# Query units between value units, own inputs in fp32, and the own recursion split anew over GpSimd and VectorE

## The diff under test

The query units leave their place behind the keys and stand between value units; the output gates move too. The products of the own inputs are fp32 matmuls of 32 rows each, with no parts and no block-diagonal copies. The matrices for them are turned in the last key unit. The key convolutions and their turns move into value units 0 and 1, with four buffers in place of two. GpSimd scans the first 16 pairs in the key stage. The own recursion has 8 steps on 10 chunks and then one join of the last chunk by the powers of lambda; GpSimd does it for pairs 0 to 25, VectorE for 26 to 31 inside value units 5 to 7 (counted from 0). VectorE's list is written along `VO_ORDER`, each `lo` behind the work of its unit.

```diff
-CHUNKS = STEPS - S0 + 1
+CHUNKS = STEPS - S0 + DSEQ // FR
...
-POOL_PAIRS, A_PAIRS = 16, 26
-VO_ORDER = [("v", 0), ("v", 1), ("v", 2), ("o", 0), ("v", 3), ("o", 1), ("v", 4), ("o", 2), ("v", 5), ("o", 3),
-            ("v", 6), ("v", 7), ("o", 4), ("o", 5), ("o", 6), ("o", 7)]
+A_PAIRS = 26
+CONV_BUFS = 4
+VO_ORDER = [("v", 0), ("v", 1), ("q", 0), ("q", 1), ("v", 2), ("q", 2), ("q", 3), ("v", 3), ("v", 4), ("o", 0),
+            ("o", 1), ("v", 5), ("o", 2), ("o", 3), ("v", 6), ("o", 4), ("o", 5), ("v", 7), ("o", 6), ("o", 7)]
 VO_LAST_V = VO_ORDER.index(("v", 7))
...
-    (10, 2, ("b", 6)), (10, 3, ("s", 6)), (11, 0, ("b", 7)), (11, 1, ("s", 7)))}
-SIDE_TURN = {task: i for i, task in enumerate(x for x in SIDE.values() if x[0] != "b")}
+    (10, 2, ("b", 6)), (10, 3, ("s", 6)), (11, 0, ("b", 7)), (11, 1, ("s", 7)),
+    (11, 2, ("m", 0)), (11, 3, ("m", 1)))}
+SIDE_TURN = {task: i for i, task in enumerate(x for x in SIDE.values() if x[0] in ("u", "own", "s"))}
...
-        def own_step(eng, after, t, pairs, su, tmp):
+        def own_step(eng, after, t, pairs, su):
+            first = 0 if t else 1
             n = pairs.stop - pairs.start
-            if t < FR:
-                shape = [P, 2, n, CHUNKS]
-                before = su[:, :, :, t - 1:OWN + FR:FR] if t else sst[:, :, pairs, S0 - 1:]
-                now = su[:, :, :, t:OWN + FR:FR]
-            else:
-                shape = [P, 2, n, 1]
-                before, now = su[:, :, :, OWN + t - 1:OWN + t], su[:, :, :, OWN + t:OWN + t + 1]
-                tmp = tmp[:, :, :, 0:1]
+            shape = [P, 2, n, CHUNKS - first]
+            before = su[:, :, :, t - 1:TO:FR] if t else sst[:, :, pairs, S0 - 1:]
+            now, tmp = su[:, :, :, t:TO - FR * first:FR], sst[:, :, pairs, 0:CHUNKS - first]
             lr, li = (lam1[:, r, :, pairs].unsqueeze(3).to_broadcast(shape) for r in range(2))
             after(eng.tensor_tensor(tmp, lr, before, ALU.mult))
             after(eng.tensor_tensor(now, now, tmp, ALU.add))
             after(eng.tensor_tensor(tmp, li, before[:, ::-1], ALU.mult))
             return eng.tensor_tensor(now, now, tmp, ALU.add)
+        def own_join(eng, after, pairs, su):
+            n = pairs.stop - pairs.start
+            shape = [P, 2, n, FR]
+            before, now, tmp = su[:, :, :, TO - FR - 1:TO - FR], su[:, :, :, TO - FR:], sst[:, :, pairs, 0:FR]
+            lr, li = (lbp[:, r, pairs, 1:].unsqueeze(1).to_broadcast(shape) for r in range(2))
+            after(eng.tensor_tensor(tmp, lr, before.to_broadcast(shape), ALU.mult))
+            after(eng.tensor_tensor(now, now, tmp, ALU.add))
+            after(eng.tensor_tensor(tmp, li, before[:, ::-1].to_broadcast(shape), ALU.mult))
+            eng.tensor_tensor(now[:, 0], now[:, 0], tmp[:, 0], ALU.subtract)
+            return eng.tensor_tensor(now[:, 1], now[:, 1], tmp[:, 1], ALU.add)
...
+            def turn_input_matrices(half):
+                pe.wait_ge(bdiag_ready, 2 * half + 2)
+                pe.wait_ge(bbt_ready, half) if half else pe.wait_ge(bwt_ready, BLOCKS)
+                for r in range(2):
+                    for q in range(4):
+                        m = pe.transpose(psum[:, 6 + r, P * q:P * (q + 1)],
+                                         bdiag[:, r, pairs_of(q), :], ident[:])
+                m.then_inc(bbt_done, 1)
...
             def own_inputs(k):
 
-                pe.wait_ge(bbt_lo_ready, 2)
-                pe.wait_ge(ud_lo_ready, k + 1)
+                pe.wait_ge(bbt_ready, 2)
 
                 pe.wait_ge(own_evac, k) if k else pe.wait_ge(conv_filled, H)
-                for r in range(2):
-                    out = psum[:, 1 + 6 * r, 0:BP * TO]
-                    for wp, rp in PARTS:
-                        m = pe.matmul(out, (bbt_hi, bbt_lo)[wp][:, r, k, :],
-                                      (ud_hi, ud_lo)[rp][k % 2][:].rearrange("p q t -> p (q t)"),
-                                      start=(wp == 0 and rp == 0), stop=(wp == 1))
-                m.then_inc(own_done, 1)
+                for q in range(BP):
+                    rows = slice(32 * q, 32 * q + 32)
+                    if q >= 2:
+                        pe.wait_ge(own_part, BP * k + q - 1)
+                    for r in range(2):
+                        first = TO * (2 * (q // 2) + r)
+                        m = pe.matmul(psum[:, 1 + 6 * (q % 2), first:first + TO], bbt[rows, r, k, :], u_own[rows, k, :],
+                                      start=True, stop=True)
+                    m.then_inc(own_part, 1)
...
+                    if (c, j, t) == (0, 0, 1):
+                        turn_stream_keys()
+                        turn_k(0)
+                        turn_k(1)
+                    elif (c, j) == (0, 0) and t > 1:
+                        turn_k(t)
+                    elif c == 0 and j in (1, 2):
+                        own_inputs(4 * (j - 1) + t)
+                    elif (c, j, t) == (0, 3, 1):
+                        turn_queries()
...
+                elif kind == "q":
+                    row_unit(n, psum[0:RQ, 6, :], xt, slice(TQ, T), 4 * j, j == 0, j == 3).then_inc(unit_done, 1)
                 else:
-                    if u == 0:
-                        pe.wait_ge(conv_filled, 8)
+                    if u == 4:
+                        pe.wait_ge(tail_ev, 1)
                     row_unit(n, psum[0:TO, 6 + c, :], xt, slice(T0, T), 4 * j, j == 0, j == 3).then_inc(unit_done, 1)
-                if (kind, u) == ("o", 2):
-                    pe.wait_ge(own_evac, BLOCKS)
-                    pe.wait_ge(conv_ready, 2 + 8)
+                if (kind, u) == ("o", 1):
+                    pe.wait_ge(conv_ready, CONV_BUFS + 8)
                     pe.wait_ge(conv_filled, 8)
                     for b in range(8):
                         m = pe.transpose(psum[0:2 * HIST, 1 + 6 * (b // 4), P * (b % 4):P * (b % 4 + 1)],
                                          conv_tail[:, b, :], ident[:])
                     m.then_inc(tail_done, 1)
-                elif (kind, u) == ("o", 3):
-                    pe.wait_ge(tail_ev, 1)
-                elif i == VO_LAST_V + 1:
+                elif (kind, u) == ("v", 7):
...
+                if (kind, u) == ("v", 0):
+                    for k in range(H):
+                        conv_fill(k)
+                    silu(0)
+                elif (kind, u) == ("v", 1):
+                    for k in range(4):
+                        own_input_evac(k)
+                    silu(1)
+                    silu(2)
+                elif (kind, u) == ("v", 2):
+                    silu(3)
+                    for k in range(4, 8):
+                        own_input_evac(k)
+                elif (kind, u) == ("q", 3):
+                    act.wait_ge(unit_done, n + 1)
+                    act.activation(q_row[:], psum[0:RQ, 6, :], ACT.Copy).then_inc(q_evac, 1)
+                elif (kind, u) == ("v", 3):
                     act.wait_ge(q_turned, 1)
                     for k in range(H, 2 * H):
                         conv_fill(k)
-                        if k > H:
-                            silu(k - 1)
-                if (kind, j) == ("v", 3):
-                    act.wait_ge(ones_ready, 1)
-                    for t in range(PT):
-                        act.wait_ge(v_tile, PT * c + t + 1)
-                        value_evac(t)
-                if i and n + 2 < U_GLU:
-                    hi(n + 2)
-                if (kind, j) == ("v", 3):
-                    act.wait_ge(unit_done, n + 1)
-                    value_evac(PT)
-                if (kind, u) == ("v", 1):
-                    silu(2 * H - 1)
-                    for k in range(4):
-                        own_input_evac(k)
-                elif (kind, u) == ("o", 0):
-                    for k in range(4, 8):
-                        own_input_evac(k)
-                if (kind, u) == ("v", 4):
-                    act.wait_ge(row_dve, 1)
-                    act.activation(r_x[:], r_x[:], ACT.Exp, scale=-1.0).then_inc(row_act, 1)
-                elif (kind, u) == ("o", 3):
-                    act.wait_ge(row_dve, 4)
-                    act.activation(r_g[:, SEQ:T], r_g[:, SEQ:T], ACT.Exp).then_inc(row_act, 1)
-                    act.dma_start(o["m_p"], r_m[:, SEQ - 1:SEQ]).then_inc(m_stored, 16)
-                    act.dma_start(o["m_s"], r_m[:, T - 1:T]).then_inc(m_stored, 16)
-                elif (kind, u) == ("o", 2):
-                    act.wait_ge(row_dve, 2)
-                    act.activation(r_z[:], r_y[:], ACT.Ln).then_inc(row_act, 1)
+                    silu(H)
+                    silu(H + 1)
+                elif (kind, u) == ("v", 4):
+                    silu(H + 2)
+                    silu(H + 3)
...
-            def own_u(k):
-                dve.wait_ge(ud_zero, 4)
-                if k >= 2:
-                    dve.wait_ge(own_done, k - 1)
-                for q in range(BP):
-                    rows = slice(32 * q, 32 * q + 32)
```

(190 more changed lines are left out.)

160 lines of the change are left out of this document (38 added, 122 removed).

## The program it belongs to

```python
proj = h @ p['w_in']                      # 2048 x 4104: q, k, v, output gate, 8 gates, u
qk, conv_new = causal_conv(proj[..., :o1], conv_buf, p['w_conv'], p['b_conv'])
# mLSTM: q, k after a convolution of 4 taps and silu; v, og straight from proj
# S5, per group: 16 inputs u, 64 complex states
bu = einsum('blgi,gpi->blgp', u, bb)      # complex
s[t] = lb * s[t-1] + bu[t]                # complex, elementwise
y = real(einsum('gip,blgp->blgi', c, s)) + d_skip * u
z = gelu(y); out_b = z * sigmoid(z @ w_glu + b_glu)
out_a = rmsnorm(mlstm(q, k, v, li, lf)) * g_mh * sigmoid(og)
x = x + rmsnorm(concatenate([out_a, out_b]) @ w_out)
x = x + rmsnorm((silu(hf @ w_gate) * (hf @ w_up)) @ w_down)   # hf = rmsnorm(x), d_ff 5632
```

## Baseline

| | |
|---|---|
| Median of 3 runs | 1037.2 us (1034.74 to 1043.46) |
| Profiled execution, slowest core (span) | 1034.4 us; cores 1016.7 to 1034.4 |
| Busy over the span | TensorE 899.8, VectorE 644.0, ScalarE 502.5, GpSimd 203.9 us |
| Busy in 260 to 480 us (11 stretches of 20 us added up) | TensorE 162.5, VectorE 155.3, GpSimd 127.3 us |
| Key units end; state outputs begin | 263.7 us; 477.5 us |
| DMA in 260 to 480 us | 0 to 135 GB/s per stretch, share 0.00 to 0.84 |

### One profiled run, no edit

How to read it: one execution, slowest core, us unless ns; L and a number is a source line. 1 busy time by engine, 2 the same in 40 slices (tenths; PEclk the granted TensorE clock), 3 DMA queues, 4 the chain that set the end, 5 groups by cost and what they waited for, 6 DMA issues and landing times.

```text
span 1034.4 us, 11564 instructions; the slowest of 8 cores (1016.7 to 1034.4 us)
## 1 busy us (share of the span) xinstructions
PE 899.8 (87%) x4521; PEld 632.8 (61%) x4521; DVE 644.0 (62%) x905; ACT 502.5 (49%) x649; POOL 203.9 (20%) x329
## 2 busy tenths in 40 slices
PE   2699999999587799757989999988998988998995
PEld 2699899787365576544655766655555545555553
DVE  4642314211279744897367798777777777777775
ACT  5442313313332243222576777666666666666664
POOL 0005703204599239800001000000000000000001
PEclk9899989989798899887789999999999999999997
DMA  9743426423741266686959999999999999999993
GB/s 263 115 76 49 65 34 65 55 29 82 113 91 42 48 129 110 82 76 124 317 169 278 329 287 330 315 323 318 316 323 321 317 318 323 317 321 317 316 320 117
DMA packets 113009, 205.29 MB, mean 198 GB/s; under 512 B 15937, under 2 KB 17157, under 8 KB 111978
## 3 DMA queue, kind: packets, MB, share of 16 engines
q1 hardware_dynamic: 110926, 199.84, 72.7%
q0 software_dynamic: 800, 3.09, 1.1%
q10 hardware_dynamic: 1228, 1.61, 0.4%
HBM read 202.71 MB, written 1.82 MB: 198 GB/s over the span
## 4 chain that ended last, share of the span: by engine, by line
PE 53%; DMA 21%; DVE 15%; ACT 6%; issue 5%; POOL 0%; POOLq 0%; SPq 0%; DVEq 0%; ACTq 0%
PE psum L644 18%; PE psum L617 16%; DMA raw<-in_w_up 8%; PE psum L1074 6%; DVE lo L1502 5%; DMA raw<-in_w_down 5%; DMA raw<-in_w_in 4%; ACT hi L1112 4%; DMA raw<-in_w_gate 3%; PE psum L654 3%; DVE conv_acc L1681 2%; PE psum L732 1%; PE psum L942 1%; DMA xrow<-in_x_rows 1%; DVE xrow L1517 1%
## 5 line engine op out<-in xcount | busy, mean ns | idle before, releaser
L1502 DVE TENSOR_TENSOR lo<-raw,hi 128x1024 fp32r<-128x1024 f32 x368 | 438.3, 1235 | 226.4 <-ACT hi L1112 226.1
L1112 ACT ACTIVATE hi<-raw 128x1024 fp32r<-128x1024 f32 x368 | 368.9, 1052 | 303.4 <-issue 91.5
L617 PE MATMUL psum<-hi,ht_hi 128*80 128x512 f32 x352 | 142.5, 405 | 24.2 <-DVE lo L1502 23.1
L644 PE MATMUL psum<-hi,xt_hi 128*128 128x512 f32 x320 | 135.9, 425 | 10.6 <-DVE lo L1502 8.9
L617 PE MATMUL psum<-hi,ht_lo 128*80 128x512 f32 x352 | 138.7, 394 | 0.0
L617 PE MATMUL psum<-lo,ht_hi 128*80 128x512 f32 x352 | 138.5, 393 | 0.0
L644 PE MATMUL psum<-hi,xt_lo 128*128 128x512 f32 x320 | 131.5, 411 | 0.0
L644 PE MATMUL psum<-lo,xt_hi 128*128 128x512 f32 x320 | 130.4, 408 | 0.0
L617 PEld LDWEIGHTS psum<-hi,ht_hi 128*80 128x80 f32 x352 | 52.2, 148 | 73.9 <-DVE lo L1502 38.7
L644 PEld LDWEIGHTS psum<-hi,xt_hi 128*128 128x128 f32 x320 | 77.7, 243 | 24.2 <-DVE lo L1502 7.7
L2136 POOL TENSOR_TENSOR xres<-xres,mix 80x512 f32<-80x512 f32 x3 | 4.2, 1403 | 420.3 <-DVE mix L1960 420.3
(11 more groups left out here) (391 smaller groups left out, 1163.0 us busy)
## 6 DMA issues: line engine op xcount, KB each, us to landing
raw<-in_w_gate SPq DMA_DIRECT2D x44, 1024.0 KB, 17.1
raw<-in_w_up SPq DMA_DIRECT2D x44, 1024.0 KB, 17.5
raw<-in_w_down SPq DMA_DIRECT2D x44, 1024.0 KB, 17.1
raw<-in_w_in SPq DMA_DIRECT2D x32, 1024.0 KB, 12.0
raw<-in_w_out SPq DMA_DIRECT2D x16, 1024.0 KB, 16.4
xrow<-in_x_rows SPq DMA_DIRECT2D x4, 1024.0 KB, 13.7
raw<-in_w_glu SPq DMA_DIRECT2D x4, 1024.0 KB, 9.5
gbc<-in_g_pre_mix ACTq DMA_DIRECT2D x1, 1024.0 KB, 10.1
```

Source lines behind the costliest of these rows:

```text
L617: m = pe.matmul(out, rows[rp][:, k0 + k, cols], w[wp][:, 512 * k:512 * (k + 1)], start=(first and k == 0 and wp == 0 and rp == 0), stop=(l ...
L644: m = pe.matmul(psum[:, V_BANK[t], :], rows(rp, 4 * j + k, t), w[wp][:, 512 * k:512 * (k + 1)], start=(j == 0 and k == 0 and wp == 0 and r ...
L1112: act.activation(hi_of(n)[:, half], raw_of(n)[:, half], ACT.Copy).then_inc(hi_ready, 1)
L1502: dve.tensor_tensor(lo_of(n)[:, half], raw_of(n)[:, half], hi_of(n)[:, half].bitcast(F32), ALU.subtract).then_inc(lo_ready, 1)
```

## Measured

The kernel now needs 1.9% more time.

The changed kernel takes 1057.0 us (median; 1052.1 to 1073.4) where the kernel before takes 1036.0 us in the same comparison: a ratio of 1.019, with a 95% interval of 1.014 to 1.024. The change makes the kernel 1.9% slower. Executions in which the cores of one die show a lower granted clock and take some per cent longer, here the one at 1073.4 us, count in the medians but not in the ratios.

What follows compares the result with a forecast made beforehand. The prediction took TensorE's idle time between the key units and the first state output as the reachable loss: 58 us less 20 left is 38 won, and 1037 less 38 is 999 us, range 983 to 1019.

Steps and rivals of the forecast that it cites:

- I leave 20 us of idle for that and for weights.: Before the first state output: TensorE idle expected to remain, for convolutions put ahead of the splits and for weights, 20 us.
- GpSimd's operations at 2.2 us each: GpSimd's own recursion: 520 elements an operation where 288 took 1.25 us, about 2.2 us, times 32, is 70 us.
- The idle time that the change can reach.: Before the first state output: weight waits of 12.9, 8.3 and 13.3 us and VectorE's 44.6 us recursion, together 79 us.
- VectorE's recursion of 44.6 us: Late in the stage's chain, 432.8 to 477.5 us, with a weight split inside; counted as time the change can reach.
- 58 less 20 is 38: Stage before the state outputs: TensorE's 58 us of idle in 260 to 480 us, less 20 us left, is 38 us won.
- the figure that the forecast used throughout: Value units on TensorE: 48 matmuls of 0.238 us, 11.4 us a unit.
- GpSimd's part: GpSimd's 26 pairs of 10 chunks: start near 320 us, end near 400 us, before the last value unit.
- the weight stream moved nearly as a block: Behind the stage: weights streaming for 474 us at a DMA share of 0.97 move as a block and keep what is won.
- The way to the other side.: VectorE's queue holds splits behind convolutions, waits in every value unit; slowed GpSimd ends after 480 us: 1052 us; slower 0.04.

## Review

### Why the prediction was wrong

**The measured outcome and its cause.** The forecast was 999 us, faster by 38 us; measured were 1057.0 us, slower by 1.9% (1.014 to 1.024). The main cause is that the change lets GpSimd's recursion run at the very time at which VectorE convolves the queries, and that these convolutions now stand between two value units. Four of them take 7.5 to 8.0 us each there and 2.3 us without GpSimd. TensorE, with the fourth value unit (value unit 3) done at 366.7 us, waits for the first two until 376.4 us to start the next, since ScalarE handles them ahead of emptying PSUM, and then 5.7 us more, until 395.2 us, for the stream values that VectorE adds behind all four. With a single wait added, so that GpSimd pauses while these convolutions run, the changed kernel is 1.0% faster than the kernel before (ratio 0.990, 0.987 to 0.993). With GpSimd's recursion left out the ratio is 0.980. GpSimd's recursion left out of the kernel before changes nothing (1.001).

The Trainium skill, "SBUF — State Buffer", section "Who interferes with whom", says that GpSimd and VectorE share a pair of SBUF ports, that one instruction holds it exclusively and the other blocks for its whole length, and that copies and `tensor_scalar` in their two-port mode, and VectorE operations with two SBUF inputs beside a GpSimd instruction that reads SBUF, need it. The traces agree with it: the convolution step with two inputs goes from 285 to 1356 ns, the three-column copy from 164 to 1458 ns, and the GpSimd operations beside them take 1.3 to 1.9 us. The runs show that the two must not run at the same time here; they do not show the ports themselves.

**"I leave 20 us of idle for that and for weights."** This is the step that failed. It put convolutions and weights in one lump, taken from no row, where TensorE is idle for 58.4 us from 263.7 us to the first state output, as long as before (57.6 us); over the eight cores it is 47.3 to 58.4 us. Of these, 15.4 us (9.7 and 5.7) are waits behind the convolutions of the queries, 7.2 us a wait behind those of the keys, and 35.4 us are waits for weights. VectorE's convolutions of the queries make up 30.3 us of the chain of waits (360.8 to 391.1 us), against some 9 us at the speed without GpSimd. The prediction took GpSimd's operations at 2.2 us each, scaled from 1.25 us by their size (measured: 1.5 to 1.8 us), and never priced what they do to VectorE's. Even with GpSimd's recursion left out 34.7 us of idle remain, so the 20 us were too few without any collision.

The trace of before could have told. VectorE's operations were slowed there too, the more the longer the GpSimd operations beside them. Six steps of a key convolution take 5.78 us beside GpSimd operations of 0.8 to 1.0 us, and 3.42 us a little later, beside operations of 0.3 to 0.8 us (kernel before, core 3):

```profile
302.35 5.78 DVE L1681 SCALAR_TENSOR_TENSOR conv_acc<-conv_in,chan,conv_acc 128x512 f32<-128x512 f32 x6
305.17 1.00 POOL L2064 TENSOR_TENSOR tree_tmp<-lam,sst 128x224 f32<-128x224 f32 x1
...
321.42 0.35 POOL L2084 TENSOR_TENSOR scan_tmp<-lam,sst 128x64 f32<-128x64 f32 x1
324.33 3.42 DVE L1681 SCALAR_TENSOR_TENSOR conv_acc<-conv_in,chan,conv_acc 128x512 f32<-128x512 f32 x6
```

And the same query convolutions ran beside these short operations of 0.35 us, at almost their own speed: 301 ns a step (groups by form, 329 to 341 us of the kernel before), against 1356 ns beside the recursion's operations of 1.3 to 1.9 us.

```profile
L1681 DVE SCALAR_TENSOR_TENSOR conv_acc<-conv_in,chan,conv_acc 128x64 f32<-128x64 f32 x12 | 3.6, 301 | 0.4
```

**"The idle time that the change can reach."** The prediction added weight waits of 12.9, 8.3 and 13.3 us and VectorE's recursion of 44.6 us to 79 us, partly overlapped by TensorE's work. How much is overlapped it did not read. In the 44.6 us of the recursion TensorE was idle for only 18.8 us, 11.1 us in front of a gate unit and 7.7 us in front of the state outputs (what TensorE waited for, 264 to 478 us of the kernel before: us in total, times, longest; the rest of the first line, 4.4 us, is an earlier wait):

```profile
PE psum L617 <- DVE lo L1502: 15.5, 2, 11.1
PE psum L906 <- DVE own_tmp L1772: 7.7, 1, 7.7
```

The weight waits did not go either. A unit's load waits until TensorE has finished the unit three places ahead, as there are three buffers. With two short units between two value units, the next value unit's weights are asked for when the last value unit ends, and a unit of 1 MB lands 13.5 us after its request (median for `w_in` in the changed kernel). Two short units (query or output-gate units, with 12 matmuls where a value unit has 48) cover only a part of that. So the changed kernel has such waits of 13.1, 14.1, 14.0 and 12.8 us in its chain, 54.0 us, and TensorE idles for 35.4 us around them. Both halves could be read ahead of time: the order of the units in the diff, and the wait of the load in the kernel. Putting the gate units one by one between the value units brought the state outputs forward but moved the kernel to a ratio of 1.0225 (1.018 to 1.027), no better than the change, as the last gate unit's weights then cost 27.4 us.

**TensorE's busy time, a term that the prediction left as it was.** "58 less 20 is 38" holds only if TensorE is busy for as long as before. It is busy for 176.0 us in place of 156.2 us up to the first state output (165.9 to 176.0 on the eight cores, 152.0 to 158.8 before). With the pause the matmuls are the same and it is busy for 162.4 us (160.5 to 163.5), so on the slowest cores 13.6 us of the 20 go with the collision: the mean granted clock of the stage is 0.79 in the changed kernel and 0.89 with the pause. The trace shows how. The granted clock is 1.00 in 320 to 340 us, with TensorE busy for 19.5 of 20 us, and 0.66 in 340 to 360 us, where it had been idle for 10 us; behind that idle time matmuls start 0.43 us apart, at the lower level of 1.2 GHz, and later 0.23 us, at 2.4 GHz. A whole value unit took 15.04 us, 0.313 us a matmul, where 42 matmuls took 9.98 us before, 0.238 us each, the figure that the forecast used throughout. So each new wait costs more than its own length. The other 6 us are mostly work: one more gate unit stands ahead of the state outputs (2.8 us), and the own inputs take about 1.4 us in each of eight turns where they took 0.9 us.

**What held.** VectorE's recursion of 44.6 us left the chain. GpSimd's part ran from 333.1 to 396.1 us, 63 us; the forecast had it at 320 to 400 us. From the first state output to the end it is 560 us after and 557 us before, so the weight stream moved nearly as a block. With the collision taken out by the pause the direction of the forecast is right and its size about a quarter: 1.0% in place of 3.7%.

**The way to the other side.** The strongest case named was VectorE's list holding back the splits, with GpSimd slowed and ending after 480 us, and 1052 us for the kernel. Splits held back behind convolutions are what happened. But the case had GpSimd slowed beside VectorE and late; it was done by 396 us, and it was VectorE that was slowed. That 1052 us lies near the measured time is in part luck. A chance of 0.04 for slower was too low.

**Open.** Why the DMA engines move only 80 to 92 GB/s at a full share in 460 to 500 us, in the kernel with the gate units apart, and 305 GB/s at a share of 0.97 behind 600 us, was not found. So a limit of the weight traffic of eight cores in this stage is not excluded as a reason for the load waits. A load that starts earlier was not measured: VectorE writes `lo` over the raw weights, so the buffer is in use until TensorE has finished, and an earlier start needs a fourth buffer. That the load waits explain the rest between 0.990 and the forecast is argued from the idle times, not shown by a run.

### What to carry to other kernels

Before work is put on GpSimd "beside" VectorE, list what VectorE does in just that stretch. A chain of many small operations pays most of one GpSimd operation for each step of its own, so it is the length of GpSimd's operations that sets the price; it costs nothing only where the chain has slack. Where both must run, a wait that makes GpSimd stand still for the few microseconds that matter can be worth more than the work it puts off. When short and long units are mixed over a ring of buffers, read for each long unit which unit's end lets its load go, and what then covers the transfer. And count what a wait or an engine's work costs by the idle time of the engine that does the bulk of the work under it, not by its length in the chain: 44.6 us of the chain were 18.8 us here.

### What was not expected of the hardware

- VectorE's slowing by GpSimd is per operation and not by size: 128x64 goes from 285 to 1356 ns, 128x3 from 164 to 1458 ns, beside GpSimd operations that take 1.3 to 1.6 us undisturbed. The 128x16 step that follows the 128x64 one without a wait of its own keeps its time (223 and 229 ns). Beside GpSimd operations of 0.35 us the 128x64 step takes 301 ns.
- The splits suffer too: four operations of 128x1024 take 9.60 us beside GpSimd and 4.63 us without.
- A GpSimd recursion cost 4% of the kernel in one place and nothing that could be measured (1.001) in another.
- DMA engines can be at a share of 1.00 and move 92 GB/s, while they move 305 GB/s at 0.97 later in the same kernel, the one with the gate units apart.
- The clock that falls behind a wait costs time of its own: with the same matmuls TensorE was busy for 176.0 us at a mean granted clock of 0.79 and for 162.4 us at 0.89.
